# A streaming-encoder trunk on eight cores: the cast weights' stores and the second tile's input move to ScalarE's DMA queue, the plan is made in rounds, and a third tile is transposed on TensorE

### Which function is being tuned?

```python
h = layer_norm(x, ln_in_g, ln_in_b)                    # (8, 8192, 1024) float32
proj = h @ w_in                                        # 1024 -> 7168
q, k, v, g_ret, x_lru, g_lru, m_ret, m_lru = split(proj)   # 512, 512, then 6 x 1024
ret = head_group_norm(chunk_retention(rotary(q), rotary(k), v))
ret_branch = (silu(g_ret) * ret) @ w_ret_proj
xc = causal_depthwise_conv(x_lru, conv_w, conv_b)      # 4 taps
hl = rg_lru(xc, w_a, b_a, w_x, b_x, lam)               # gates, then a scan over the rows
lru_branch = (silu(g_lru) * hl) @ w_lru_proj
merged = sigmoid(m_ret + b0) * ret_branch + sigmoid(m_lru + b1) * lru_branch
out = layer_norm(alpha * h + merged @ w_out, ln_out_g, ln_out_b)
```

### Which lines change?

ScalarE issues the stores of the cast weights (`keep`), at 3 us after the planned first use of the unit, and the input loads and saves of the second macro tile (m = 1). The bodies of these steps are those that SyncE's program had. The planner is run six times: each round hands the next one the times at which it expects the casts to have landed, and a TensorE step that needs a cast unit is planned no earlier. Its paces and its costs of a cast change. TensorE transposes the input of the third macro tile too, through `PE_INPUTS`; the constants of the last norm, whose buffer holds the identity for the transposes, then wait for these as well.

```diff
+PE_INPUTS = 3
-PACE = {0: 1.4, 1: 1.15}
+PACE = {0: 1.1, 1: 1.02}
...
     def pe(self, us, *step):
+        self.now = max(self.now, self.arrivals.get(unit_of(step), self.now))
         self.put(self.now, *step)
...
 def make_plan(nm):
-    p = Plan()
+    arrivals = {}
+    for _ in range(6):
+        plan, arrivals = plan_once(nm, arrivals)
+    return plan
...
-            if i + 1 < min(nm, PE_MACROS) and j in H_TURNS:
+            if i + 1 < min(nm, PE_INPUTS) and j in H_TURNS:
                 input_norm(p, i + 1, H_TURNS.index(j), p.now - 20.0)
                 turn_h(p, i + 1, H_TURNS.index(j))
...
-CAST_US = {"t": 10.0, "s": 2.7}
+CAST_US = {"t": 10.0, "s": (3.2, 3.2, 4.2, 4.2, 4.2, 4.2)}
+KEEP_AFTER_US = 3.0
...
         def ready(c):
             left, old, use = due[c]
-            return min(max(left, kept.get((c[0], old), left)), use - 4.0) if old is not None else left
+            return max(left, kept.get((c[0], old), left))
         clock = max(clock, min(ready(c) for c in due))
         c = min((c for c in due if ready(c) <= clock), key=lambda c: due[c][2])
         at = max(ready(c), clock - CAST_LEAD_US)
         use = due.pop(c)[2]
-        clock += CAST_US[c[0]]
-        p.put(at, "cast", *c)
-        p.put(max(at + 0.5, min(clock + 2.0, use + 0.5)), "keep", *c)
-        kept[c] = max(at + 0.5, min(clock + 2.0, use + 0.5)) + 5.0
+        unit = rings[c[0]][c[1]]
+        clock += CAST_US["t"] if c[0] == "t" else CAST_US["s"][unit[1] // 8]
+        arrivals[unit] = clock + 2.0
+        p.put(min(at, use - 1.0), "cast", *c)
+        p.put(use + KEEP_AFTER_US, "keep", *c)
+        kept[c] = use + KEEP_AFTER_US + 5.0
+    return arrivals
...
 # hT_tile, and a_c in act_program likewise
-            if m < PE_MACROS:
+            if m < PE_INPUTS:
                 q.wait_ge(h_c, 2 * (m * 4 + s + 1))
...
 # act_program
+                elif k == "keep":
+                    r, j = t[1], t[2]
+                    u = rings[r][j][1]
+                    landed(q, r, j)
+                    e.dma_start(out=(wts_d if r == "t" else wss_d)[u], in_=slot_of(r, j)[:]).then_inc(w_kept[r][slots[r][j].slot], 16)
+                elif k == "x_ld" and m == 1:
...
+                elif k == "a_sv" and m == 1:
...
 # sp_program
-                elif k == "keep":
...
-                elif k == "x_ld":
+                elif k == "x_ld" and m != 1:
...
                     if n == 2:
                         q.wait_ge(b_qt, 8 * min(PE_MACROS, n_macro))
+                        q.wait_ge(h_mm, 8 * min(PE_INPUTS, n_macro))
-                elif k == "a_t" and m >= PE_MACROS:
+                elif k == "a_t" and m >= PE_INPUTS:
...
-                elif k == "a_sv":
+                elif k == "a_sv" and m != 1:
```

More of the change, by code:

```diff
@@ L42, with __init__ @@
 class Plan:
-    def __init__(self):
+    def __init__(self, arrivals):
         self.steps = []
+        self.arrivals = arrivals
         self.now = 0.0
@@ L234, in make_plan, with plan_once @@
 def make_plan(nm):
-    p = Plan()
+    arrivals = {}
+    for _ in range(6):
+        plan, arrivals = plan_once(nm, arrivals)
+    return plan
+def plan_once(nm, arrivals):
+    p = Plan(arrivals)
     first_norm(p)
@@ L245, in make_plan @@
             block(p, i, nm, j)
-            if i + 1 < min(nm, PE_MACROS) and j in H_TURNS:
+            if i + 1 < min(nm, PE_INPUTS) and j in H_TURNS:
                 input_norm(p, i + 1, H_TURNS.index(j), p.now - 20.0)
                 turn_h(p, i + 1, H_TURNS.index(j))
-        if i + 1 < nm and i + 1 >= PE_MACROS:
+        if i + 1 < nm and i + 1 >= PE_INPUTS:
             for s, at in enumerate((0.07, 0.36, 0.55, 0.72)):
@@ L278, with place_casts @@
 CAST_LEAD_US = 8.0
-CAST_US = {"t": 10.0, "s": 2.7}
+CAST_US = {"t": 10.0, "s": (3.2, 3.2, 4.2, 4.2, 4.2, 4.2)}
+KEEP_AFTER_US = 3.0
 Slot = collections.namedtuple("Slot", "slot before casts loads")
-def place_casts(p, due):
-    clock, kept = FIRST_CAST_AT, {}
+def place_casts(p, due, rings):
+    clock, kept, arrivals = FIRST_CAST_AT, {}, {}
     while due:
@@ L333, in with_loads @@
                 p.put(max(left, first[u][0] - T_AHEAD_US) if r == "t" else left, "load", r, j)
-    place_casts(p, casts_due)
-    return p.order(), rings, slots, {u: last[u][1] for u in last}, bank_table(p)
+    arrivals = place_casts(p, casts_due, rings)
+    return (p.order(), rings, slots, {u: last[u][1] for u in last}, bank_table(p)), arrivals
 HOLD_US = {"qk": 7.0, "v": 8.0, "y": 4.5, "xl": 8.6, "sc": 5.0, "kv": 4.4, "a": 3.2, "i": 3.2, "mr": 6.2, "g": 8.0, "o": 5.4,
@@ L539, in hT_tile @@
         def hT_tile(q, m, s):
-            if m < PE_MACROS:
+            if m < PE_INPUTS:
                 q.wait_ge(h_c, 2 * (m * 4 + s + 1))
             else:
-                q.wait_ge(a_hT[s], 16 * (m - PE_MACROS + 1))
+                q.wait_ge(a_hT[s], 16 * (m - PE_INPUTS + 1))
         def qk_turned(q, m, u, s):
@@ L757, in act_program @@
                     q.wait_ge(a_h, a + 1)
-                    if (a - 1) // 4 < PE_MACROS:
+                    if (a - 1) // 4 < PE_INPUTS:
                         q.wait_ge(h_mm, 2 * a)
                     else:
-                        q.wait_ge(a_hT[(a - 1) % 4], 16 * ((a - 1) // 4 - PE_MACROS + 1))
+                        q.wait_ge(a_hT[(a - 1) % 4], 16 * ((a - 1) // 4 - PE_INPUTS + 1))
                     e.copy(h_tile(a), x_tile(a)[:]).then_inc(a_hb, 1)
@@ L781, in act_program @@
                            src("rt", m, c).rearrange("p (k t) -> p k t", k=4)).then_inc(r_c, 1)
+                elif k == "keep":
[4 more added lines that the diff above has]
+                elif k == "x_ld" and m == 1:
+                    a = m * 4 + t[2]
+                    if a >= NS + 2:
+                        q.wait_ge(*h_saved(a - 2))
+                        q.wait_ge(a_hb, a - 1)
+                    e.dma_start(out=x_tile(a)[:], in_=x_d[a * 128:(a + 1) * 128, :]).then_inc(x_landed(a)[0], 16)
+                elif k == "a_sv" and m == 1:
+                    a = m * 4 + t[2]
+                    q.wait_ge(a_h, a + 1)
+                    e.dma_start(out=hscr_d[a * 128:(a + 1) * 128, :], in_=x_tile(a)[:]).then_inc(h_saved(a)[0], 16)
                 elif k == "rcast":
```

### What did one profiled run look like?

One profiled execution on the slowest core, in us unless ns is written; L12 is line 12 of the kernel. 1 busy time (PEld: TensorE's weight loads), 2 busy tenths in 40 slices (PEclk: granted clock), 3 DMA queues, 4 the chain that ended last, 5 costly groups with the idle time before them and its releaser, 6 DMA issues.

```text
span 2623.0 us, 47266 instructions; the slowest of 8 cores (2604.5 to 2623.0 us)
## 1 busy us (share of the span) xinstructions
PE 2429.0 (93%) x11680; PEld 1131.4 (43%) x11680; DVE 2065.2 (79%) x3350; ACT 1740.2 (66%) x2366; POOL 1798.1 (69%) x1939
## 2 busy tenths in 40 slices
PE   4557689999999999999999999999999999999987
PEld 2223334444444444444444444444444444444433
DVE  5484576978889797888979798888979788897863
ACT  2595463857768485866858586785858677684841
POOL 6375467677676777677776767778686776766553
PEclk9788899999999999999999999999999999999998
DMA  9876898686887879697777868777786868777554
GB/s 214 194 176 97 222 205 228 202 253 205 263 206 223 242 205 246 186 281 206 241 211 209 245 202 252 217 255 204 222 238 213 242 197 269 208 229 201 179 176 149
DMA packets 377368, 564.98 MB, mean 215 GB/s; under 512 B 204048, under 2 KB 219408, under 8 KB 359696
## 3 DMA queue, kind: packets, MB, share of 16 engines
q1 hardware_dynamic: 368752, 540.43, 69.9%
q0 software_dynamic: 8352, 21.53, 6.0%
HBM read 434.48 MB, written 103.81 MB: 205 GB/s over the span
## 4 chain that ended last, share of the span: by engine, by line
PE 55%; DMA 12%; DVE 11%; issue 10%; POOL 6%; ACT 3%; SPq 2%; DVEq 1%; POOLq 0%; ACTq 0%
PE pb L736 7%; PE pb L627 7%; PE pb L619 7%; PE pb L727 5%; PE pb L720 5%; PE pb L683 5%; PE pb L689 4%; PE pb L704 4%; PE pb L710 4%; DMA rs<-wss 4%; DMA rs<-ws 4%; PE pb L635 4%; DVE rA L1005 3%; DVE xc L1016 2%; POOL ta L1160 2%
## 5 line engine op out<-in xcount | busy, mean ns | idle before, releaser
L1016 DVE SCALAR_TENSOR_TENSOR xc<-pb,dq,xc 128x511 f32<-128x511 f32 (+2 forms) x384 | 285.6, 744 | 31.2 <-DVE xc L1016 2.8
L1036 DVE TENSOR_TENSOR_SCAN ti<-av,carry,ta 128x512 f32<-128x512 f32 x128 | 254.6, 1989 | 37.0 <-POOL ta L1160 36.9
L1132 POOL TENSOR_TENSOR rB<-rA,ob 128x512 bf16<-128x512 f32 x128 | 174.0, 1359 | 150.9 <-DVE rA L1005 150.8
L704 PE MATMUL pb<-hT,rs 128*128 128x512 bf16 x1024 | 245.9, 383 | 30.7 <-DMA rs<-ws 22.1
L720 PE MATMUL pb<-retT,rs 128*128 128x512 bf16 x1024 | 244.3, 382 | 13.7 <-DMA rs<-wss 11.4
L727 PE MATMUL pb<-lruT,rs 128*128 128x512 bf16 x1024 | 244.5, 382 | 10.6 <-POOL lruT L1169 7.6
L710 PE MATMUL pb<-hT,rs 128*128 128x512 bf16 x1024 | 245.7, 383 | 8.5 <-DMA rs<-ws 6.7
L683 PE MATMUL pb<-hT,rs 128*128 128x512 bf16 x1024 | 248.3, 386 | 0.7 <-DMA rs<-wss 0.7
L635 PE MATMUL pb<-rt,hT 128*128 128x512 bf16 x1024 | 244.6, 382 | 3.0 <-DVE rA L993 3.0
L689 PE MATMUL pb<-hT,rs 128*128 128x512 bf16 x1024 | 242.8, 380 | 1.1 <-DMA rs<-wss 1.1
L627 PE MATMUL pb<-rt,hT 128*128 128x512 bf16 x1024 | 235.1, 383 | 6.0 <-DVE ob L1053 5.5
(11 more groups left out here) (118 smaller groups left out, 5259.1 us busy)
## 6 DMA issues: line engine op xcount, KB each, us to landing
rs<-wss SPq DMA_DIRECT2D x720, 256.0 KB, 4.7
rt<-wts SPq DMA_DIRECT2D x120, 1024.0 KB, 7.3
ob<-hscr SPq DMA_DIRECT2D x64, 512.0 KB, 6.6
out<-ob SPq DMA_DIRECT2D x64, 512.0 KB, 3.0
xb<-x SPq DMA_DIRECT2D x60, 512.0 KB, 5.8
hscr<-xb SPq DMA_DIRECT2D x60, 512.0 KB, 4.9
rscr<-rB SPq DMA_DIRECT2D x120, 128.0 KB, 2.5
rs<-ws POOLq DMA_DIRECT2D x48, 256.0 KB, 6.8
```

The source lines that it names most:

```text
L704: i = e.matmul(to, w[:, kc * 128:(kc + 1) * 128], hT[m % 3][:, kc, :], start=(kc == 0), stop=(kc == 7))
L1016: e.scalar_tensor_tensor(xc[p][:, n:512], x[:, 0:512 - n], Q(w, c), xc[p][:, n:512], ALU.mult, ALU.add).then_inc(d_cv, 1)
```

### How long did it take before?

| | before |
|---|---|
| time, median of 3 runs | 2625.48 us (2623.54 to 2811.13) |
| profiled execution, its own time | 2624.57 us |
| its span on the slowest core | 2623.0 us (cores 2604.5 to 2623.0) |
| TensorE (PE) busy | 2429.0 us, 93% |
| VectorE (DVE) busy | 2065.2 us, 79% |
| ScalarE (ACT) busy | 1740.2 us, 66% |
| GpSimd (POOL) busy | 1798.1 us, 69% |
| DMA | 564.98 MB, mean 215 GB/s |
| chain that ended last | PE 55%, DMA 12%, DVE 11%, issue 10% |

### Did it help?

Change in run time: -0.66%.

The changed kernel takes 0.9934 of the time before (95% interval 0.991 to 0.9958): 2604 to 2610 us against 2623.5 to 2625.5, some 17 us less. The ratios leave out the executions in which the cores of one die showed a clearly lower granted clock than the others, such as two of the changed kernel's at 0.84 to 0.87 that took 2877 and 2945 us. In the two profiled executions the mean span of the eight cores goes from 2614.5 to 2594.6 us.

What follows compares the result with a forecast made beforehand. It saw gain only in the first 420 us, with TensorE idle for 140 us and SyncE's queue behind its waits; -14 input, -14 casts, -4 clock and +4 transposes gave -28 us: 2598 us, range 2560 to 2640.

Steps and rivals of the forecast that it cites:

- The cast waits: First 420 us: a third of TensorE's waits for cast slabs (33.8 us) and the 1 MB unit (8.4 us) goes, -14 us.
- strongest way to the other side: Slab slots held some 8 us longer; if 32 second-tile casts each expose 1.5 us more, the time ends near 2645 us.
- The second tile's input: First 420 us: half of the 27.3 us that the second tile's transposes wait for ScalarE's copy goes, -14 us.
- The clock: 60 to 180 us: some of TensorE's granted clock, only 0.75 to 0.80 in three stretches, comes back, -4 us.
- TensorE's added transposes: TensorE gains four input transposes of 1.0 us each, +4 us.

### Why was the prediction wrong in part?

**The cause of the outcome.** The kernel is 17 us faster, and some 15 us are won before the first tile's merge: there it is the later place of the cast weights' stores, issued by ScalarE after the unit's use and not by SyncE at its landing, together with the later place that the planner then gives to the casts into those slots. With that part alone the merge began at 221.7 us, before 237.2, with the whole change 222.1. GpSimd, which issues the casts, then waited 9.5 us for slots whose store hadn't landed, before 31.8. In the second tile that part costs again: slots are held longer, and TensorE's waits for cast slabs rise from 18.9 us to 40.3. Turning the third tile's input on TensorE gives back 7.5 us of this (the first output matmul at 384.3 us, with the DMA transposes put back 391.8).

**Forecast: 28 us faster, likeliest 2598 us; measured: 17 us faster, near 2608.** The direction, and the place (the first 420 us, nothing in the steady part), were right: TensorE's waits up to 440 us fell by 20.0 us (135.3 to 115.3, mean of eight cores), from there to the end by 2.5 (35.1 to 32.6).

**The cast waits: forecast -14 us. This is the step that failed.** It took SyncE's queue, which stood 196.1 us for cast slabs, for what lay behind TensorE's waits for them, and counted a third of these waits as won. Taken over eight cores, the slab waits went from 18.9 to 32.8 us in 0 to 440 us, so 13.9 us up; those for the 1 MB units from 7.9 to 7.4. Two things decided this, and neither was that queue.

- The one long wait, 21.7 us on core 0, stood behind a DMA transpose of the third tile's input, issued 4 us before the merge. Over 15 us long on four of the eight cores before, it was as long with the stores' part alone (20.8 us on core 0, up to 27.8 on others), and gone once TensorE made these transposes: at most 3.9 us on any core with only these transposes changed, 4.2 with the whole change.
- The held slots raised the others. The prediction had named this as its strongest way to the other side: a slot is held until a store that begins 3 us after the use has landed. It put that at 1.5 us for each of 32 casts, 48 us; measured with the stores' part alone it was 21.4 us in all (18.9 to 40.3), and it is not an alternative to the gain but a term of the same sum.

**The second tile's input: forecast -14 us from the 27.3 us of waits for ScalarE's copy `hb`, because its x loads would leave a blocked queue.** The waits fell by more, from 27.9 to 9.6 us as a mean over 0 to 440 us, and the net gain of that stage was 15.1 us (first merge matmul 237.2 to 222.1). That the size came out is luck, as the reason did not hold. With only the x loads and h saves moved to ScalarE, the load was issued 29 us earlier and the `hb` waits stayed at 27.6 us; with only these put back on SyncE the full gain remained (0.9922 of the time before). And the stores' part alone brought the stage its 15 us with 25.3 us of `hb` waits still in it. What it removed were the waits for `rB` and `xcb`, results of GpSimd, 24.1 us together before and 2.8 then. The full change reached the same point by other waits: `hb` 18.3 us less (brought by the new rounds and paces, as it stayed with the input's loads back on SyncE, at 10.9 us, and was absent with the stores' part alone), `rB` and `xcb` only 8.3 less (15.8), and a new wait of 9.8 us for the gates' weights `rgw`. The wait of the largest sum was not the lever, and one kind of wait could stand in for another.

**The clock: forecast -4 us.** The granted clock rose in the stretches concerned (0.79, 0.75 and 0.80 to 0.83, 0.83 and 0.97), but it didn't pay by itself. The mean span fell by 19.9 us and the mean waits by 22.5 us, so the busy time rose by 2.6 us, which is about what the new transposes take (4 groups at 0.61 us, 2.4 us).

**What the second queue gave.** Not much by itself: with both issuers moved and nothing else the kernel was 25 us slower. The DMA engines were 0.89 busy in 60 to 120 us before and 0.98 after, at 205 and 224 GB/s. Nor was it issue time, at 0.33 us for a store. The Trainium skill, "DMA: Bandwidth & Descriptors", section "Issuing engines are not separate DMA queues", says that issuing from several engines only saves the time on the sequencer that it takes to initiate the DMAs. The run with both issuers moved agrees in that no gain came from a second queue; what was won lay in what the programs of the issuing engines wait for, and when.

**TensorE's added transposes: forecast +4 us.** They cost 2.4 us, and the forecast left out what they take away: a DMA transpose that slows the casts around it. Put back on the DMA, the transposes raised the cast waits from 30.0 to 37.5 us and put the first output matmul 7.5 us later; on this term the forecast had the wrong sign.

**The sum** as measured: the first tile -15.1 us; the second +9.1 by the held slots (with the stores' part alone 15.5 us gained at the first merge matmul, 6.4 left at the first output matmul) and -7.5 by the third tile's transposes. That makes -13.5, and the first output matmul came 14.9 us earlier; with a few us more to the end it was 19.9 in the mean span and 17 in device time. These terms come from one profiled execution each, so they are known to a few us.

Open: which of the stores' new place, the casts' new place and the new issuer wins the first tile's 15 us, as only the issuer was tried alone (stores left on SyncE but placed after the use, and casts moved alone, weren't); and what the rounds and the new paces are worth where the third tile is turned on TensorE (its `hb` waits, 20.1 us on the old plan and 0.4 on the new one, say that they then matter).

### What carries over to other kernels?

A DMA that waits for something should be planned where that something is long done, as it holds up all that stands behind it in its issuer's program; moving it to another issuer without a new place only moved the wait, and on an engine that computes it cost 25 us here. Before counting a queue's waits as gain, ask for each what the last engine waits for after they are gone: of the 288 us that SyncE stood for casts, the kernel got back 17. When one wait is much longer than its like, look at what else the DMA engines were doing just before it: here it was one transpose. And a buffer freed later is a term of the sum, so look for traffic that can be taken off the same stretch to pay for it, such as DMA transposes that a partly idle TensorE can do.

### What did the runs show of the hardware?

- One DMA transpose of 128 rows by 1024 in bf16, issued just ahead of weight casts, took 22 to 31 us to land on the eight cores of the kernel before, and the slab casts issued around it took 11 to 35 us; without it these casts took 12 to 17 us. On core 0 the DMA engines moved 85 GB/s in the 20 us around it, and 184 GB/s where TensorE made the transposes. The next three transposes took 10.9, 9.4 and 6.1 us on that core.
- With the four transposes of a tile put back on the DMA, TensorE's waits for cast slabs were 7.5 us longer; TensorE needs 2.4 us to do the same.
- The 1 MB stores took 19.6 us to land (median over all cores) in the kernel before and 13.5 us after, the 256 KB stores 4.7 and 5.0 us. Their place isn't the only thing in this: with both issuers moved and the old places the 1 MB stores took 15.8 us.
- An issue of a store on ScalarE's queue took 0.33 us, on SyncE's 0.32 us. A store that waits for a cast holds up the computing engine that issues it: ScalarE stood 153 us for casts in 0 to 440 us, as a mean of the cores.
